# Attention's heads scaled by their norm before they are split, in the output projection of a hybrid encoder block

**Profiler page.** The page is one execution under the profiler, slowest core; times in us unless marked ns, Lnnn a source line. Parts: engine busy times, 40 slices in busy tenths (PEclk is TensorE's granted clock), DMA queues, the critical chain, the costliest instruction groups (busy, mean ns, idle before and its releaser), DMA issues.

```text
span 480.4 us, 7360 instructions; the slowest of 8 cores (474.0 to 480.4 us)
## 1 busy us (share of the span) xinstructions
PE 424.6 (88%) x2866; PEld 380.1 (79%) x2866; DVE 316.4 (66%) x403; ACT 263.6 (55%) x434; POOL 180.9 (38%) x163
## 2 busy tenths in 40 slices
PE   3879879876799979998899589999999999999992
PEld 2669779863467756775689479999999999999991
DVE  5358587985596796857599866555555565556543
ACT  4497379735178766769582544444444444444441
POOL 0034867964845343437455711112121121211102
PEclk9979979995599998999799879999999999999997
DMA  7899978001910000000143427555555555553002
GB/s 210 235 309 341 340 261 246 2 0 34 276 66 1 0 0 2 0 1 0 44 133 103 160 87 209 188 181 192 195 179 179 193 197 177 181 189 115 1 1 88
DMA packets 21075, 63.87 MB, mean 133 GB/s; under 512 B 3088, under 2 KB 4368, under 8 KB 20144
## 3 DMA queue, kind: packets, MB, share of 16 engines
q1 hardware_dynamic: 21040, 63.40, 41.3%
HBM read 62.34 MB, written 1.05 MB: 132 GB/s over the span
## 4 chain that ended last, share of the span: by engine, by line
PE 57%; DVE 14%; issue 2%; POOL 2%; ACT 1%; DVEq 0%; ACTq 0%
PE ps L70 13%; PE ps L72 13%; PE ps L71 13%; DVE mx L1216 3%; PE ps L910 3%; DVE p_lo L788 3%; PE ps L944 3%; PE ps L935 2%; PE ps L945 2%; PE ps L946 2%; PE ps L936 2%; DVE rden L1239 1%; POOL x L871 1%; DVE mix_lo L1274 1%; DVE rden L1252 1%
## 5 line engine op out<-in xcount | busy, mean ns | idle before, releaser
L886 POOL TENSOR_TENSOR silu<-silu,rs 128x256 f32<-128x256 f32 x22 | 31.0, 1411 | 152.4 <-ACT silu L1192 152.4
L788 POOL TENSOR_TENSOR p_lo<-probs,p_hi 128x512 fp32r<-128x512 f32 (+1 forms) x30 | 40.3, 1345 | 58.8 <-ACT p_hi L65 58.8
L1092 ACT ACTIVATE probs<-ps 128x512 f32<-128x512 f32 (+1 forms) x68 | 40.6, 598 | 39.3 <-PE ps L936 38.6
L1216 DVE TENSOR_REDUCE mx<-ps 128x1 f32<-128x1024 f32 x32 | 38.7, 1218 | 15.0 <-PE ps L910 14.9
L65 ACT ACTIVATE rounded<-ws_raw 128x1024 fp32r<-128x1024 f32 x33 | 34.7, 1056 | 24.8 <-PE ps L72 24.8
L788 DVE TENSOR_TENSOR p_lo<-probs,p_hi 128x512 fp32r<-128x512 f32 (+1 forms) x38 | 32.1, 851 | 20.1 <-ACT p_hi L65 20.0
L65 ACT ACTIVATE p_hi<-probs 128x512 fp32r<-128x512 f32 (+1 forms) x68 | 42.1, 625 | 0.0
L70 PE MATMUL ps<-wkv_hi,rounded 128*128 128x256 f32 x112 | 33.1, 296 | 1.6 <-DVE x_lo L400 1.4
L65 ACT ACTIVATE k_st<-ws_raw 128x1024 fp32r<-128x1024 f32 x19 | 20.1, 1057 | 23.8 <-PE ps L72 23.8
L944 PE MATMUL ps<-p_hi,v_hi 128*128 128x512 f32 (+1 forms) x68 | 29.4, 433 | 4.1 <-DVE p_lo L788 3.7
L65 ACT ACTIVATE v_lo<-ws_raw 128x1024 fp32r<-128x1024 f32 x18 | 19.1, 1059 | 24.9 <-PE ps L72 24.9
(11 more groups left out here) (256 smaller groups left out, 1563.3 us busy)
## 6 DMA issues: line engine op xcount, KB each, us to landing
ws_raw<-in_w_stream SPq DMA_DIRECT2D x74, 512.0 KB, 3.5
x_tok<-in_x_tok SPq DMA_DIRECT2D x16, 512.0 KB, 10.8
ws_raw<-in_x_rest SPq DMA_DIRECT2D x7, 1024.0 KB, 15.5
ws_raw<-in_w_qu SPq DMA_DIRECT2D x16, 256.0 KB, 8.9
x_own<-in_x_own SPq DMA_DIRECT2D x4, 288.0 KB, 6.7
q_raw<-in_w_kv SPq DMA_DIRECT2D x2, 512.0 KB, 11.2
rope<-in_rope SPq DMA_DIRECT2D x1, 720.0 KB, 20.4
out_x<-y_out SPq DMA_DIRECT2D x2, 256.0 KB, 2.7
```

The source lines that it names most:

```text
L788: subtract(p_lo[0:r, n % RING, :], probs[0:r, n % P_RING, :], p_hi[0:r, n % RING, :].bitcast(F32), ALU.subtract).then_inc(pool_lo_done if ...
L1092: act.activation(probs[0:r, n % P_RING, :], ps[0:r, 4 + (g + kt) % 2, :], ACT.Exp, scale=SCALE).then_inc(exp_done, 1)
L1216: dve.tensor_reduce(mx[:, g, h, half:half + 1], ps[:, 2 * half:2 * half + 2, :].rearrange("p b n -> p (b n)"), AX.X, ALU.max).then_inc(chu ...
```

**Starting point.**

| | before |
|---|---|
| time, median of 3 runs | 482.74 us (482.66 to 483.47) |
| profiled execution | 482.47 us |
| span of its slowest core (cores: 474.0 to 480.4) | 480.4 us |
| PE busy | 424.6 us (88%) |
| DVE busy | 316.4 us (66%) |
| ACT busy | 263.6 us (55%) |
| POOL busy | 180.9 us (38%) |

**Task.**

```python
attn = rmsnorm(gqa_bidirectional(q, k, v), attn_out_norm[l])
pool = rmsnorm(multiscale_pool(u, w_pool[l]), pool_scale[l])
mixed = jnp.concatenate([attn, pool], axis=-1)       # 512 + 512 channels
h_res = h_res + mixed @ w_out[l]
h = rmsnorm(h_res, norm_ffn[l])
gu = h @ w_ffn_in[l]                                 # 1024 -> 2 x 2816
h_res = h_res + (jax.nn.silu(gu[..., :D_FF]) * gu[..., D_FF:]) @ w_ffn_down[l]
return rmsnorm(h_res, norm_final)[:, N_META:]
```

**Modification.** VectorE multiplies the four head tiles by the attention's reciprocal norm (`o_scaled`), and the split into high and low parts reads that. The attention half's banks then come out normalised, and one VectorE addition of the bank to the pooling half with the residual gives `x2`. The scaled copy `t_mix` and GpSimd's additions of it go. The squares' sums of the heads move one bank ahead on TensorE, the split of the heads comes behind the norm on ScalarE and VectorE, as four whole tiles where it was six parts, and the cut of weight tile 5 moves from GpSimd to VectorE. GpSimd's running sum of the squares of `x2` starts with one addition instead of a copy.

```diff
...
     X2_SUMS, OUT_SUMS, UP, WIDE = 3, 2, 2, 4
     MIX_SUMS = 7
     UP_X2 = X2_SUMS - UP
-    SUMS_AT = 2
+    SUMS_AT = 1
     ATTENTION, POOLING = 0, 1
 
-    POOL_CUTS = (3, 4, 5)
+    POOL_CUTS = (3, 4)
     LAST = GROUPS // 2
-
-    EARLY = [(0, slice(0, OWN)), (1, slice(0, OWN)), (2, slice(0, P)), (3, slice(0, P))]
-    LATE = [(2, slice(P, OWN)), (3, slice(P, OWN))]
-    PARTS = EARLY + LATE
-    MIX_READY = (1, 2, 5, 6)
 
     with ExitStack() as ctx:
         sem = lambda n: ctx.enter_context(nc.semaphore(n))
...
             for b in range(OUT_PAIRS):
                 pool.wait_ge(base_scaled, b + 1)
                 pool.tensor_tensor(x2[:, pair(b), :], x2[:, pair(b), :], m.x_own[:, pair(b), 0:OWN], ALU.add).then_inc(base_done, 1)
-            for b in range(OUT_PAIRS - 1):
-                pool.wait_ge(t_done, b + 1)
-                pool.wait_ge(base_done, b + 1)
-                pool.tensor_tensor(flat(x2, b), flat(x2, b), t_mix[:, b % 2, :], ALU.add).then_inc(x2_done, 1)
-                if b == 1:
-                    pool.wait_ge(sq2_done, 1)
-                    pool.tensor_copy(sum_x2[:], sq_x2[:, 0, :]).then_inc(sum2_done, 1)
-            for b in range(1, OUT_PAIRS - 1):
-                pool.wait_ge(sq2_done, b + 1)
-                pool.wait_ge(sum2_done, b)
-                pool.tensor_tensor(sum_x2[:], sum_x2[:], sq_x2[:, b % 2, :], ALU.add).then_inc(sum2_done, 1)
+            pool.wait_ge(sq2_done, 2)
+            pool.tensor_tensor(sum_x2[:], sq_x2[:, 0, :], sq_x2[:, 1, :], ALU.add).then_inc(sum2_done, 1)
+            pool.wait_ge(sq2_done, 3)
+            pool.wait_ge(sum2_done, 1)
+            pool.tensor_tensor(sum_x2[:], sum_x2[:], sq_x2[:, 0, :], ALU.add).then_inc(sum2_done, 1)
             pool.wait_ge(rs2_done, 1)
             for f in range(FT):
                 pool.wait_ge(silu_done, f + 1)
...
                         else:
                             hi, lo = mix_hi, mix_lo
                             if b == 0 and j == 0:
-                                pe.wait_ge(mix_lo_done, MIX_READY[k])
+                                pe.wait_ge(mix_lo_done, k + 1)
                         c = slice((GROUPS * j + k) * P, (GROUPS * j + k + 1) * P)
                         last = matmul3(pe, ps[:, bank, j * OWN:(j + 1) * OWN], w_hi[w % HI][:, c], w_lo[w % HI][:, c],
                                        hi[:, k, :], lo[:, k, :], k == 0, k == GROUPS - 1)
...
 
             def x2_sums():
                 last = OUT_PAIRS - 1
-                pe.wait_ge(sd_mix_done, 2)
                 pe.wait_ge(base_scaled, OUT_PAIRS)
-                pe.wait_ge(sum2_done, last)
+                pe.wait_ge(sum2_done, 2)
                 for j in range(2):
                     pe.matmul(ps[:, X2_SUMS, 0:OWN], ones[:], sum_x2[:, j * OWN:(j + 1) * OWN], start=j == 0, stop=False)
                 pe.wait_ge(sq2_done, OUT_PAIRS)
...
                         split_w(0)
                 high(s, NKT - 1)
 
-            def mix_high(i):
-                k, t = PARTS[i]
-                split_hi(act, mix_hi[:, k, t], m.o_sb[:, k, t], g_mix[:, k:k + 1]).then_inc(mix_hi_done, 1)
+            def mix_high(k):
+                act.wait_ge(o_scaled_done, k // 2 + 1)
+                split_hi(act, mix_hi[:, k, :], o_scaled[:, k, :], g_mix[:, k:k + 1]).then_inc(mix_hi_done, 1)
 
             def mix_square(k, t):
                 act.activation(sq_mix[:, k, t], m.o_sb[:, k, t], ACT.Square).then_inc(sq_mix_done, 1)
...
 
             def square_x2(b):
                 if b >= 2:
-                    act.wait_ge(sum2_done, b - 1)
+                    act.wait_ge(sum2_done, 1)
                 act.activation(sq_x2[:, b % 2, :], flat(x2, b), ACT.Square).then_inc(sq2_done, 1)
 
             q_high(0, 0)
...
             output(STEPS - 1)
             mix_square(slice(0, LAST), slice(0, OWN))
             mix_square(slice(LAST, GROUPS), slice(0, P))
-            for i in range(len(EARLY)):
-                mix_high(i)
             mixer_norm(POOLING)
             split_w(HI)
-            for i in range(len(LATE)):
-                act.wait_ge(last_o, i + 1)
-                mix_high(len(EARLY) + i)
+            act.wait_ge(last_o, 2)
             mix_square(slice(LAST, GROUPS), slice(P, OWN))
             split_w(HI + 1)
             mixer_norm(ATTENTION)
+            for k in range(GROUPS):
+                mix_high(k)
             split_w(HI + 2)
             split_w(HI + 3)
             for b in range(OUT_PAIRS):
                 split_w(2 * OUT_PAIRS + b)
-                x2_ready(act, b)
+                act.wait_ge(x2_done, b + 1)
                 x2_high(2 * b)
                 x2_high(2 * b + 1)
                 square_x2(b)
...
                 dve.wait_ge(w_hi_done, w + 1)
                 dve.tensor_tensor(w_lo[w % HI], m.w_raw[:, w % RAW, :], w_hi[w % HI].bitcast(F32), ALU.subtract).then_inc(w_lo_done, 1)
 
-            def mix_low(i):
-                k, t = PARTS[i]
-                dve.wait_ge(mix_hi_done, i + 1)
-                dve.scalar_tensor_tensor(mix_lo[:, k, t], m.o_sb[:, k, t], g_mix[:, k:k + 1], mix_hi[:, k, t].bitcast(F32),
+            def scale_heads(j):
+                by = rs_mix[:, ATTENTION, :].unsqueeze(1).broadcast_to([P, 2, OWN])
+                dve.tensor_tensor(o_scaled[:, pair(j), :], m.o_sb[:, pair(j), :], by, ALU.mult).then_inc(o_scaled_done, 1)
+
+            def mix_low(k):
+                dve.wait_ge(mix_hi_done, k + 1)
+                dve.scalar_tensor_tensor(mix_lo[:, k, :], o_scaled[:, k, :], g_mix[:, k:k + 1], mix_hi[:, k, :].bitcast(F32),
                                          ALU.mult, ALU.subtract).then_inc(mix_lo_done, 1)
 
             def mixer_reciprocal(i):
...
                 dve.reciprocal(rs_mix[:, i, :], rs_mix[:, i, :]).then_inc(rs_mix_done, 1)
                 dve.wait_ge(rs_mix_done, n)
 
-            def scaled_half(out, bank, i):
-                by = rs_mix[:, i, :].unsqueeze(1).broadcast_to([P, 2, OWN])
-                return dve.tensor_tensor(out.rearrange("p (j n) -> p j n", j=2), ps[:, bank, :].rearrange("p (j n) -> p j n", j=2),
-                                         by, ALU.mult)
-
             def base(b):
 
+                by = rs_mix[:, POOLING, :].unsqueeze(1).broadcast_to([P, 2, OWN])
                 dve.wait_ge(w_used, b + 1)
-                scaled_half(flat(x2, b), b, POOLING).then_inc(base_scaled, 1)
+                dve.tensor_tensor(x2[:, pair(b), :], ps[:, b, :].rearrange("p (j n) -> p j n", j=2), by, ALU.mult).then_inc(base_scaled, 1)
 
             def x2_low(d):
                 dve.wait_ge(h_hi_done, d + 1)
...
             split_w(2)
             normalise_last(0)
             normalise_last(1)
-            for i in range(len(PARTS)):
-                mix_low(i)
             mixer_reciprocal(POOLING)
             base(0)
+            base(1)
             mixer_reciprocal(ATTENTION)
-            for b in range(1, OUT_PAIRS):
-                base(b)
-            for w in range(HI, 2 * HI):
-                split_w(w)
+            scale_heads(0)
+            scale_heads(1)
+            for k in range(GROUPS):
+                mix_low(k)
+            split_w(HI + 1)
+            base(2)
+            base(3)
+            split_w(HI + 2)
+            split_w(HI + 3)
             for b in range(OUT_PAIRS):
                 dve.wait_ge(w_used, OUT_PAIRS + b + 1)
-                if b >= 2:
-                    dve.wait_ge(x2_done, b - 1)
-                scaled_half(t_mix[:, b % 2, :], WIDE + b, ATTENTION).then_inc(t_done, 1)
-                if b == OUT_PAIRS - 1:
-                    dve.wait_ge(t_done, OUT_PAIRS)
-                    dve.wait_ge(base_done, OUT_PAIRS)
-                    dve.tensor_tensor(flat(x2, b), flat(x2, b), t_mix[:, b % 2, :], ALU.add).then_inc(x2_last, 1)
+                dve.wait_ge(base_done, b + 1)
+                dve.tensor_tensor(flat(x2, b), ps[:, WIDE + b, :], flat(x2, b), ALU.add).then_inc(x2_done, 1)
                 if b:
                     x2_low(2 * b - 2)
                     x2_low(2 * b - 1)
```

**After the run.** Change in run time: -1.1%.

| | before | after |
|---|---|---|
| time, median of 4 executions | 482.85 us | 477.72 us |
| profiled execution | 482.47 us | 477.93 us |
| span of its slowest core (all cores) | 480.4 us (474.0 to 480.4) | 475.8 us (470.2 to 475.8) |

Timed together, the ratio is 0.9888, 95% interval 0.9859 to 0.9916: 4.1 to 6.8 us less. One of the four executions of the kernel after (500.94 us, four cores at a granted clock of 0.81 to 0.86) and several on the chip of the experiments were slow, and the ratios leave them out. The experiments ran on another chip, where the kernel after was not timed again, so their times are compared as ratios to the kernel before on that chip, and by a stretch of the trace that came out alike on all eight cores.

What follows compares the result with a forecast made beforehand. The prediction took VectorE to set the pace around the attention half, not TensorE. Its terms, 5.3 + 1 - 1 = 5.3, were taken as about 5.5 us less: 477.2 us, with 8 chances in 10 between 473.5 and 480.0.

Steps and rivals of the forecast that it cites:

- the pass: VectorE, first scaled bank to last low part: one addition per bank shortens 15.0 us to 9.7, a gain of 5.3.
- the clock: TensorE before 284 us: shorter idling spares part of the lowered clock, counted as 1 us gained.
- a wait: Ahead of the attention half: with the norm before the heads' split, TensorE waits some 1 us, counted as lost.
- VectorE sets the pace: From 264.46 to 279.48 us VectorE, not TensorE, limits; a microsecond saved ahead of 284.0 us should reach the end.
- The mis-sized term: Eight low parts in VectorE's stretch from first bank to last low part, at 0.42 us each, 3.3 us in all.
- The other side: Ahead of the attention half: GpSimd's additions hold up VectorE, TensorE waits some 6 us, 484 us; slower by over 0.2%: 0.05.

**Why the prediction was right.**

The forecast was 477.2 us, about 5.5 less (its own terms, 5.3 for the pass, 1 for the clock and 1 lost to a wait, add up to 5.3), within 473.5 to 480.0; the kernel took 477.72 us, 5.1 less. The main cause is VectorE's pass over the attention half's four banks, from the first bank to the last low part of the normalised rows' input: 15.02 us before, 10.19 after, 4.83 less, because one addition in it replaces scaling, the way to GpSimd and back, and the separate addition. With the single addition per bank undone and the norm kept ahead, the pass was 14.52 us and the time, on another chip, 0.9975 of the kernel before (0.9941 to 1.001), against 0.9888 (0.9859 to 0.9916) for the whole change.

VectorE sets the pace there, as the forecast said: before, TensorE waited 7.3 us for the low parts, after 2.5, and its next weight tile starts 4.15 us earlier. Behind that, 195.84 us before and 195.40 after remain to the end, so what is saved ahead is kept.

**The pass, forecast to shrink from 15.0 to 9.7 us, a gain of 5.3: right in kind, 0.5 too large.** Where the time went, by VectorE's rows in the two traces (a weight cut writes the low part of a weight tile; the low parts are those of the normalised rows' input, `h_lo`):

| in VectorE's pass, us | before | after |
|---|---|---|
| four passes over a bank | 2.7 | 2.7 |
| separate addition of the last bank | 1.03 | 0 |
| idle, waiting for what GpSimd and then ScalarE make | 1.67 | 0 |
| three weight cuts | 5.24 | 3.64 |
| eight low parts | 4.88 | 4.53 |
| consecutive rows overlap | -0.5 | -0.7 |
| pass | 15.02 | 10.19 |

The cuts were 1.71, 1.23 and 2.30 us before, and 1.21, 1.22 and 1.21 after. The two long ones of before began beside a running addition of GpSimd; VectorE's timeline and then GpSimd's, in the kernel before:

```profile
265.06 1.71 DVE L1269 TENSOR_TENSOR rounded<-ws_raw,rounded 128x1024 fp32r<-128x1024 f32 x1
...
268.50 1.33 DVE L1295 SCALAR_TENSOR_TENSOR h_lo<-x,g_ffn,h_hi 128x256 fp32r<-128x256 f32 x2 [1.13 <-ACT h_hi L65]
...
272.12 1.89 DVE L1295 SCALAR_TENSOR_TENSOR h_lo<-x,g_ffn,h_hi 128x256 fp32r<-128x256 f32 x2
273.93 2.30 DVE L1269 TENSOR_TENSOR v_hi<-ws_raw,v_hi 128x1024 fp32r<-128x1024 f32 x1
...
276.86 1.03 DVE L1350 TENSOR_TENSOR x<-x,t_mix 128x512 f32<-128x512 f32 x1
```

```profile
259.95 5.74 POOL L871 TENSOR_TENSOR x<-x,x_own 128x512 f32<-128x512 f32 x3 [1.10 <-DVE x L1285]
265.66 3.50 POOL L875 TENSOR_TENSOR x<-x,t_mix 128x512 f32<-128x512 f32 x2
...
273.68 3.67 POOL L882 TENSOR_TENSOR sum_x<-sum_x,sq_x 128x512 f32<-128x512 f32 x2
```

The mis-sized term is the low parts. The forecast took eight at 0.42 us, 3.3 in all; they took 4.53, and 0.7 us by which rows overlap, which it left out, hid part of that. Its unit came from the last four of before (277.82 us), which ran when GpSimd had finished (277.35). In the kernel after GpSimd still sums the squares in the pass, and low parts that meet it take longer: two took 1.59 us where an undisturbed pair took 0.87. VectorE's timeline and GpSimd's, in the kernel after:

```profile
269.33 1.59 DVE L1273 SCALAR_TENSOR_TENSOR h_lo<-x,g_ffn,h_hi 128x256 fp32r<-128x256 f32 x2
270.84 1.21 DVE L1248 TENSOR_TENSOR v_hi<-ws_raw,v_hi 128x1024 fp32r<-128x1024 f32 x1
```

```profile
268.95 1.29 POOL L861 TENSOR_TENSOR sum_x<-sq_x 128x512 f32<-128x512 f32 x1 [5.50 <-ACT sq_x L1136]
271.22 1.96 POOL L864 TENSOR_TENSOR sum_x<-sum_x,sq_x 128x512 f32<-128x512 f32 x1 [0.98 <-ACT sq_x L1136]
```

In these rows the instruction that starts second is held up, on either engine. The pair of low parts began at 269.33 us, behind GpSimd's 268.95, and took 1.59 us; the weight cut began at 270.84 us, ahead of GpSimd's 271.22, and kept its 1.21 us, while that addition of GpSimd took 1.96 us, where the one at 268.95 had taken 1.29.

**The split of the gain, which the forecast did not make.** It counted VectorE's instructions. With GpSimd given three additions of the same size that nobody waits for, the pass of the changed kernel rose from 10.19 to 12.30 us. By that measure about 2.1 of the 4.83 us are VectorE's own instructions being held up while GpSimd works; the table gives 1.95 for the same, 1.60 in the cuts and 0.35 in the low parts. With all additions moved to VectorE in the kernel before, and the norm left behind the projection, the pass was 13.27 us: taking GpSimd's additions out gains only 1.75, since four additions of about 1 us each then stand in the pass. The other 3.08 came with the norm ahead.

The Trainium skill, page "SBUF — State Buffer", section "Who interferes with whom", says that a VectorE instruction with two inputs in SBUF contends with a GpSimd instruction that reads SBUF. The same section of the Trainium skill says that one with at most one SBUF input, outside the two-port modes, does not contend with GpSimd. The traces agree: with GpSimd's extra additions the weight cuts and low parts, which have two SBUF inputs, stretched (1.21 to 2.29 us, 0.87 to 1.84 for a pair), while the addition of a PSUM bank took 0.68 us with GpSimd at work and without.

**The clock, counted as 1 us gained: wrong on the core that decides.** The step said shorter idling should spare part of the lowered clock. The stretch at half clock did get shorter on the slowest core, from about 273 to 283 us before to about 273 to 280 after, but the time that went was mostly idle. The work that VectorE's last low parts release, the rest of the gate tile and the sums, ran at half clock as before, and for longer: from the end of its last wait to the up tile's first matmul TensorE took 6.35 us after (273.51 to 279.86) and 5.66 before (278.35 to 284.01), where the clock came back during the sums. Stretches of 2 us, slowest core before (length; busy us of TensorE's matmuls, its weight loads, VectorE, ScalarE, GpSimd; granted clock as a share of 2.4 GHz; DMA share, GB/s):

```profile
276.00:278.00 2.00, 0.00 (x0) 0.00 (x0) 1.97 (x4) 0.20 (x2) 1.35 (x1) 0.50 0.30 80
...
282.00:284.00 2.00, 2.00 (x9) 1.66 (x8) 0.00 (x0) 0.00 (x0) 0.00 (x0) 0.70 0.64 244
```

From the last low part to the next norm's reciprocal it took 5.75 us instead of 5.08. The eight cores took 4.68 to 5.08 us before; after, five took 5.63 to 5.76 and three 2.94, 2.95 and 4.23. But the time is that of the slowest core, so the term is -0.7, not +1.

**A wait of 1 us ahead of the attention half, counted as a loss: it came, nearer 2 us, and cost nothing.** TensorE began that half 14.4 us after the first reciprocal of the last heads' softmax sums, where it was 12.5 before, and ended it some 1.2 us later. VectorE, which sets the end, reached the first bank only 0.13 us later (20.72 against 20.59 us): the low parts of the heads, beside which two weight cuts of GpSimd ran before, fell from 6.14 to 1.68 us and paid for the multiplications (1.45), one more weight cut (1.22) and some 2 us by which two other instructions stretched (below). The step that failed is charging a wait of TensorE to a stretch in which VectorE sets the pace. It and the clock's 1 us cancelled in the forecast: both terms were wrong, and that the total came out so close owes that much to luck.

On the slowest core the sum is then: earlier start 0.13, norm ahead -0.13, pass 4.83, lowered clock -0.67, rest 0.44, together the 4.6 us by which the spans of the profiled executions differ (480.4 and 475.8).

**The other side, 484 us if GpSimd's additions held up VectorE ahead of the attention half.** Where the forecast looked for it, it did not happen: the two multiplications took 1.45 us and the four low parts 1.68, for GpSimd's first two additions ended at 255.3 us, just as the multiplications began at 255.0. But two other instructions were held up there. The last heads' scaling took 1.98 us beside a weight cut of GpSimd (0.58 before), and VectorE's cut from 260.38 us took 1.93 beside the residual's additions (1.33 before). VectorE's timeline and GpSimd's, in the kernel after:

```profile
248.21 1.98 DVE L1235 TENSOR_TENSOR o_sb<-oT,rden 64x128 f32<-64x128 f32 x2
...
260.38 1.93 DVE L1248 TENSOR_TENSOR v_hi<-ws_raw,v_hi 128x1024 fp32r<-128x1024 f32 x1
```

```profile
247.38 2.38 POOL L856 TENSOR_TENSOR rounded<-ws_raw,rounded 128x1024 fp32r<-128x1024 f32 x1 [1.42 <-ACT rounded L65]
...
259.94 3.51 POOL L859 TENSOR_TENSOR x<-x,x_own 128x512 f32<-128x512 f32 x2 [4.63 <-DVE x L1269]
```

**What to carry to other kernels.**

Moving a scaling from a product's output to its input paid here because the engine that empties the output banks sets the pace: scaling and addition become one instruction, and the hand-off to a second engine goes. Moving an addition to another engine is not free for the first one; look whether its own instructions stretch while the other works, and which of the two starts first, and cost them from rows that overlap as they will. A gain from a clock that recovers should be counted only if the slowest core gets it.

**What was not expected of the hardware.**

GpSimd work that nothing waits for lengthened VectorE's pass by 2.11 us (10.19 to 10.21 us on the eight cores without it, 12.30 on all eight with it), while additions with one input in PSUM stayed at 0.68 us.

Cores with the same pattern of waits had different clocks. In the kernel after, TensorE's waits for the low parts were 0.53 and 1.92 us on core 4, 0.48 and 1.93 us on core 6; on all eight they were 0.48 to 0.58 and 1.92 to 1.93. The stretches of 2 us, first of core 4, then of core 6 (length; busy us of TensorE's matmuls, its weight loads, VectorE, ScalarE, GpSimd; granted clock as a share of 2.4 GHz; DMA share, GB/s):

```profile
272.00:274.00 2.00, 0.49 (x2) 0.49 (x3) 2.00 (x5) 1.40 (x4) 1.17 (x1) 0.73 0.63 184
274.00:276.00 2.00, 2.00 (x11) 2.00 (x11) 1.78 (x3) 0.12 (x1) 0.00 (x0) 0.50 0.37 145
276.00:278.00 2.00, 2.00 (x8) 1.64 (x7) 0.00 (x0) 0.00 (x0) 0.00 (x0) 0.50 0.56 203
```

```profile
270.00:272.00 2.00, 1.45 (x11) 1.45 (x12) 2.00 (x5) 1.15 (x3) 0.21 (x1) 1.00 0.80 201
272.00:274.00 2.00, 2.00 (x12) 1.79 (x12) 0.82 (x1) 0.00 (x0) 0.00 (x0) 1.00 0.20 76
```

Core 4 fell to half of 2.4 GHz in its longer wait and stayed there for the gate tile and the sums; core 6 kept full clock through the same work, as did core 3 alone of the others. From the last low part to the next norm's reciprocal that is 5.75 us against 2.94, 2.8 us of the 5.6 by which their spans differ (475.8 and 470.2); the rest arose earlier, for core 6 reached the first bank 3.0 us sooner. Why one falls and the other doesn't was not tried and stays open.
